# Gate values through a DRAM table filled by GpSimd scatters, in place of one-hot matmuls, in a product-key expert layer

## The edit

The gates of the prompt tokens no longer go through one-hot matmuls. A table of 128 blocks x 128 experts x 256 tokens lies in DRAM and is set to zero in an earlier stage. For each of the two prompt tiles VectorE works out the place of each of the 128 choices of a token (8 heads x 16), sums the gates of equal experts with one accumulating instruction for each choice, and sends repeated choices to a spare block; GpSimd then scatters the 128 columns of the tile into the table, one indirect DMA each. In the V pass the table comes back two blocks at a time and VectorE multiplies the hidden activations with it. The Q, U and V parts are one block of program with unrolled loops; TensorE has four output buffers for the items in place of two; top-k work is interleaved with the splitting of weights by a static clock; residual rows and the norm's weights are loaded in the middle of the V pass; the order of the last three tiles is 2, 0, 1.

Cut to its core, with removed lines left out (they stand in the functions above):

```diff
+        g_dram = nc.dram_tensor("gate_scratch", [NBLK + 1, P, SEQ], F32).ap()
+        zero_g = mask_mem.sb("zero_g", [P, SEQ])
+        g_clear, g_zeroed = sem("g_clear"), sem("g_zeroed")
...
+                sp.wait_ge(g_clear, 1)
+                for n in range(4):
+                    sp.dma_start(g_dram[32 * n:32 * n + 32].rearrange("b p t -> p b t"),
+                                 zero_g[:].unsqueeze(1).to_broadcast([P, 32, SEQ])).then_inc(g_zeroed, 16)
...
+                sp.wait_ge(g_zeroed, 64)
...
+        NQ = 16
         TP = SEQ
...
+        V0 = NQ + NBLK
+        EXP_AFTER = {13: 0, 62: 1, 110: 2}
+        MOVE_AT = 122
+        landed = lambda n: 16 * (n // 4 + 1)
+        row_step = lambda j: 12 + 7 * j // 4
+        ROW_AT = {row_step(j): j for j in range(64)}
...
+                def load(n, src):
                     if n >= 4:
                         sp.wait_ge(t_lo, n - 3)
...
+                    sp.dma_start(wide(raw[n % 4]), src).then_inc(t_in[n % 4], 16)
+                def gate_pair(k):
+                    if k >= 4:
+                        sp.wait_ge(g_used, k - 3)
+                    sp.dma_start(gring[:, k % 4].rearrange("p (b t) -> p b t", b=2),
+                                 g_dram[2 * k:2 * k + 2].rearrange("b p t -> p b t")).then_inc(g_in[k % 4], 16)
+                for n in range(NQ):
+                    load(n, inp["w_q"][n].rearrange("p k n -> p (k n)"))
                     if n == 1:
                         sp.dma_start(keysT, inp["keysT"]).then_inc(keys_in, 16)
...
+                for b in range(NBLK):
+                    if b == MOVE_AT:
+                        sp.wait_ge(idx_ready, 1)
+                        sp.dma_start(idx_v[64:128], idx_u[0:64, 0, 64:128]).then_inc(idx_moved, 16)
+                        sp.dma_start(idx_a[64:128], idx_u[0:64, 1, 64:128]).then_inc(idx_moved, 16)
+                        sp.wait_ge(gate_ready, 1)
+                        sp.dma_start(gate_s[64:128], picked_s[0:64, 2, 64:128]).then_inc(idx_moved, 16)
+                    load(NQ + b, inp["uT"][b].rearrange("p k n -> p (k n)"))
+                for v in range(4):
+                    load(V0 + v, inp["v"][v])
+                for i in range(2):
+                    sp.wait_ge(g_added[i], 16 * P)
+                for k in range(3):
+                    gate_pair(k)
+                for v in range(4, NBLK):
+                    load(V0 + v, inp["v"][v])
+                    if v % 2 == 0 and v < NBLK - 2:
+                        gate_pair(v // 2 + 1)
+                    if v == 40:
+                        sp.wait_ge(c_lo, X2_FREE // 2)
+                        for i, (c0, w) in enumerate(PT):
+                            sp.dma_start(x2[0:w, i], x1_dram[c0:c0 + w]).then_inc(rows_in, 16)
+                        sp.dma_start(nf, inp["norm_f"].to_broadcast([P, D])).then_inc(rows_in, 16)
+                for n, i in enumerate(LAST):
+                    c0, w = PT[i]
+                    sp.wait_ge(y_done, n + 1)
+                    sp.dma_start(out["y"][c0:c0 + w], x2[0:w, i]).then_inc(rows_out, 16)
+                sp.wait_ge(rows_out, 64 + 48)
...
+                for i in range(2):
+                    for g in range(PH):
+                        pool.wait_ge(g_listed[i], g + 1)
+                        for j in range(TOPK * g, TOPK * g + TOPK):
+                            pool.indirect_dma_start(g_rows, bass.IndirectOffsetOnAxis(ap=idx_g[:, i, j:j + 1], axis=0),
+                                                    gates[:, i, j:j + 1], None).then_inc(g_added[i], 16)
                 pool.wait_ge(idx_moved, 48)
...
+                for half in range(2):
+                    pool.wait_ge(hs_out[half], 16 * (NBLK // 16))
+                def gather_act(j):
+                    pool.indirect_dma_start(act_s[:, j:j + 1], None, hs_rows,
+                                            bass.IndirectOffsetOnAxis(ap=idx_a[:, j:j + 1], axis=0)).then_inc(ag_in[j // 16], 16)
+                def gather_v(j):
+                    if j >= 4:
+                        pool.wait_ge(s_added, j - 3)
+                    pool.indirect_dma_start(vg[j % 4], None, v_rows,
+                                            bass.IndirectOffsetOnAxis(ap=idx_v[:, j:j + 1], axis=0)).then_inc(vg_in[j % 4], 16)
+                for j in range(16):
+                    gather_act(j)
+                for j in range(4):
+                    gather_v(j)
+                for j in range(16, 64):
+                    gather_act(j)
+                    if j >= 28 and j % 3 == 0:
+                        gather_v(4 + (j - 30) // 3)
+                for j in range(4 + (63 - 30) // 3 + 1, 64):
+                    gather_v(j)
...
+                def gelu(n):
+                    b = n - NQ
+                    act.wait_ge(t_mm, n + 1)
+                    if b == LOW_B:
+                        act.wait_ge(low_dead, 1)
+                    if b == MID_B:
+                        act.wait_ge(g_listed[0], PH)
+                        act.wait_ge(g_listed[1], PH)
+                    if b == SAMPLE_B:
+                        act.wait_ge(low_dead, 2)
+                    if b == LAST_B:
+                        act.wait_ge(idx_moved, 48)
+                    if b % 8 == 0 and b >= 16:
+                        act.wait_ge(hs_out[b // 8 % 2], 16 * (b // 16))
+                    act.activation(hs[:, b // 8 % 2, b % 8], ph[:, n % 4, TP:NT], ACT.Gelu).then_inc(hs_done, 1)
+                    act.activation(hid[:, b], ph[:, n % 4, 0:TP], ACT.Gelu).then_inc(h_done, 1)
+                    if b % 8 == 7:
+                        act.wait_ge(hs_done, b + 1)
+                        act.dma_start(hs_dram[:, b - 7:b + 1], hs[:, b // 8 % 2]).then_inc(hs_out[b // 8 % 2], 16)
...
+                def coef_high(k):
+                    act.wait_ge(g_used, k + 1)
+                    act.wait_ge(t_mm, V0 + 2 * k - 2 if k >= 2 else V0)
+                    act.activation(ch[k % 2], hflat[:, 2 * TP * k:2 * TP * k + 2 * TP], ACT.Copy).then_inc(c_hi, 1)
+                for n in range(V0 + 2):
+                    high(n)
+                    if 0 <= n - 2 < NQ:
+                        query_out(n - 2)
+                    if 0 <= n - 4 < NQ:
                         scores_out(n - 4)
...
+                    if n - 2 >= NQ:
+                        gelu(n - 2)
+                        if n - 2 - NQ in EXP_AFTER:
+                            exponent(EXP_AFTER[n - 2 - NQ])
+                for v in range(NBLK):
+                    if v % 2 == 0:
+                        coef_high(v // 2)
+                    if v >= 2:
+                        high(V0 + v)
...
+                def block_sum(v):
+                    n, k = V0 + v, v // 2
+                    a_hi, a_lo = (t[k % 2][:, TP * (v % 2):TP * (v % 2) + TP] for t in (ch, cl))
+                    w_hi_, w_lo_ = wide(hi[n % 2]), wide(lo[n % 2])
+                    def product(a, b, i, begin=False, end=False):
+                        for h in range(2):
+                            ins = pe.matmul(acc[:, i, h], a[:, P * i:P * i + P], b[:, 512 * h:512 * h + 512],
+                                            start=begin, stop=end)
+                        return ins
+                    if v == 0:
+                        pe.wait_ge(s_ready, NQ)
+                    pe.wait_ge(c_hi, k + 1)
+                    pe.wait_ge(t_hi, n + 1)
+                    if v == NBLK - 1:
+                        pe.wait_ge(c_lo, k + 1)
+                        pe.wait_ge(t_lo, n + 1)
+                        for i in range(2):
+                            product(a_hi, w_hi_, i)
+                            product(a_lo, w_hi_, i)
+                            product(a_hi, w_lo_, i, end=True).then_inc(y_full14, 1)
+                        return
+                    product(a_hi, w_hi_, 0, begin=v == 0)
+                    product(a_hi, w_hi_, 1, begin=v == 0)
+                    pe.wait_ge(c_lo, k + 1)
+                    product(a_lo, w_hi_, 0)
+                    product(a_lo, w_hi_, 1)
+                    pe.wait_ge(t_lo, n + 1)
+                    product(a_hi, w_lo_, 0)
+                    product(a_hi, w_lo_, 1).then_inc(t_mm, 1)
+                for v in range(NBLK):
+                    if v == NBLK - 4:
+                        pe.wait_ge(both_ready, 1)
+                        pe.wait_ge(s_added, 64)
+                        pe.wait_ge(h_done, NBLK)
+                        for h in range(2):
+                            ins = pe.matmul(psm[0:64, h], both, acc_s[:, 512 * h:512 * h + 512], start=True, stop=True)
+                        ins.then_inc(y_full14, 1)
+                    block_sum(v)
...
+                clock, lows = [0.0], [0]
+                due = lambda n: 3.52 * (n - NQ - 5) - 1.0
+                def low(n):
                     lows[0] += 1
...
+                    dve.wait_ge(t_hi, n + 1)
```

(198 more changed lines are left out.)

543 lines of the change are left out of this document (122 added, 421 removed).

## The program it belongs to

```python
def peer(h, w_q, sub_keys, u_tab, v_tab):        # 8 heads, 128 keys, top 16, 16384 experts
    def block(xb):
        q = (xb @ w_q).reshape(PEER_BLOCK, PEER_HEADS, 2, D_KEY // 2)
        s = jnp.einsum('thpc,pnc->thpn', q, sub_keys).astype(jnp.float32)
        sv, si = lax.top_k(s, PEER_TOPK)
        cand = (sv[:, :, 0, :, None] + sv[:, :, 1, None, :]).reshape(
            PEER_BLOCK, PEER_HEADS, PEER_TOPK * PEER_TOPK)
        best, flat = lax.top_k(cand, PEER_TOPK)
        i1 = jnp.take_along_axis(si[:, :, 0], flat // PEER_TOPK, axis=-1)
        i2 = jnp.take_along_axis(si[:, :, 1], flat % PEER_TOPK, axis=-1)
        idx = i1 * N_KEYS + i2
        gate = jax.nn.softmax(best, axis=-1)
        act = jax.nn.gelu(jnp.einsum('thkd,td->thk', u_tab[idx], xb).astype(jnp.float32),
                          approximate=False)
        coef = (gate * act).astype(xb.dtype)
        return jnp.einsum('thk,thkd->td', coef, v_tab[idx])

x = x + peer(rmsnorm(x, norm2), peer_wq, peer_keys, peer_u, peer_v)
return rmsnorm(x, norm_f), ...
```

## Baseline

| What | before |
|---|---|
| median of 3 runs | 1409.49 us (1393.41 to 1410.26) |
| span of the profiled execution | 1405.5 us |
| device time of the launches, all | 1410.26, 1409.49, 1393.41 us |
| PE busy | 1298.2 us (92%) |
| DVE busy | 1011.3 us (72%) |
| ACT busy | 509.6 us (36%) |
| POOL busy | 213.3 us (15%) |
| first matmul of the query projection | between 420 and 440 us |
| first matmul of the V pass | 1042.6 us |
| end of the chain's last matmul stretch | 1376.4 us |

### Profiler output for the unedited kernel

The page is one execution under the profiler, slowest core; times in us unless marked ns, Lnnn a source line. Parts: engine busy times, 40 slices in busy tenths (PEclk is TensorE's granted clock), DMA queues, the critical chain, the costliest instruction groups (busy, mean ns, idle before and its releaser), DMA issues. The chain is left out here.

```text
span 1405.5 us, 26492 instructions
## 1 busy us (share of the span) xinstructions
PE 1298.2 (92%) x9906; PEld 1148.7 (82%) x9906; DVE 1011.3 (72%) x1880; ACT 509.6 (36%) x859; POOL 213.3 (15%) x180
## 2 busy tenths in 40 slices
PE   6999875889888999999978999999999999999996
PEld 5988742678437999999978999999988888888885
DVE  4466687622434888989876888887865555799997
ACT  4432215221113344343432333332334444444444
POOL 1030111010000000000040000000027720155551
PEclk9999776995798999999999999999999999999999
DMA  6432110300215335554533444443456666799997
GB/s 222 136 119 76 60 70 17 152 4 2 94 38 169 116 115 169 150 158 149 159 120 105 126 129 126 125 127 113 127 168 202 193 193 194 226 378 381 383 394 253
DMA packets 62365, 219.18 MB, mean 156 GB/s; under 512 B 9168, under 2 KB 9728, under 8 KB 61248
## 3 DMA queue, kind: packets, MB, share of 16 engines
q1 hardware_dynamic: 48608, 180.10, 39.4%
q0 software_dynamic: 11360, 33.64, 6.4%
q10 hardware_dynamic: 2304, 4.20, 0.8%
HBM read 207.44 MB, written 10.42 MB: 155 GB/s over the span
## 5 line engine op out<-in xcount | busy, mean ns | idle before, releaser
L1634 ACT ACTIVATE hi<-raw 128x1024 fp32r<-128x1024 f32 x272 | 288.5, 1061 | 568.9 <-PE ph L1761 385.7
L1638 DVE TENSOR_TENSOR lo<-raw,hi 128x1024 fp32r<-128x1024 f32 x272 | 338.4, 1270 | 164.8 <-ACT hi L1634 148.9
L1757 PE MATMUL ph<-xh,hi 128*128 128x320 f32 x1152 | 351.0, 318 | 6.2 <-ACT hi L1634 6.2
L1758 PE MATMUL ph<-xl,hi 128*128 128x320 f32 x1152 | 343.4, 312 | 0.0
L1757 PEld LDWEIGHTS ph<-xh,hi 128*128 128x128 f32 x1152 | 219.7, 191 | 9.2 <-ACT hi L1634 6.5
L1758 PEld LDWEIGHTS ph<-xl,hi 128*128 128x128 f32 x1152 | 219.7, 191 | 0.0
L1761 PE MATMUL ph<-xh,lo 128*128 128x320 f32 x1152 | 194.0, 311 | 10.0 <-DVE lo L1638 10.0
L1761 PEld LDWEIGHTS ph<-xh,lo 128*128 128x128 f32 x1152 | 175.5, 189 | 11.6 <-DVE lo L1638 11.6
L2017 POOL DMA_INDIRECT vg<-in_v,idx_v x64 | 94.5, 1476 | 467.4 <-POOLq L1640 309.4
L2118 PE MATMUL acc<-hi,xh 128*128 128x512 f32 x512 | 137.0, 389 | 3.0 <-ACT hi L1634 3.0
L2118 PE MATMUL acc<-lo,xh 128*128 128x512 f32 x512 | 137.7, 391 | 0.0
(11 more groups left out here) (363 smaller groups left out, 1576.1 us busy)
## 6 DMA issues: line engine op xcount, KB each, us to landing
raw<-in_uT SPq DMA_DIRECT2D x128, 512.0 KB, 3.6
raw<-in_v SPq DMA_DIRECT2D x128, 512.0 KB, 4.1
wraw<-in_w_in SPq DMA_DIRECT2D x30, 512.0 KB, 3.7
raw<-in_w_q SPq DMA_DIRECT2D x16, 512.0 KB, 3.7
wo<-in_w_out SPq DMA_DIRECT2D x4, 1024.0 KB, 11.1
hs_scratch<-hs ACTq DMA_DIRECT2D x16, 256.0 KB, 2.0
sth<-in_state_h SPq DMA_DIRECT2D x1, 2048.0 KB, 8.0
out_hgrn_s<-stn SPq DMA_DIRECT2D x1, 2048.0 KB, 7.5
```

What stands on the lines that cost most here:

```text
L1634: act.activation(wide(hi[slot]), wide(raw[r]), ACT.Copy).then_inc(t_hi, 1)
L1638: dve.tensor_tensor(wide(lo[slot]), wide(raw[r]), wide(hi[slot]), ALU.subtract).then_inc(t_lo, 1)
L1757: pe.matmul(o, hi[slot][:, c], xh[:, c], start=c == 0, stop=False)
L1758: pe.matmul(o, hi[slot][:, c], xl[:, c], start=False, stop=False)
```

## A guess before measuring

TensorE was taken to bound the changed stages, with the V pass waiting for GpSimd's table: V start near 985 us + 350 V pass + 12 tail = 1347 us; predicted 1345 us, range 1290 to 1400.

## Measured

Run time went up by 2.2%.

The change made the kernel slower: 1433.16 us (median of 4 runs, 1424.72 to 1438.79) against 1401.45 us for the kernel before (the three runs above and one more), a ratio of 1.0219 with a 95% interval of 1.0140 to 1.0298: the loss is clear of noise, and its size lies between 1.4 and 3.0%. The profiled execution has a span of 1422.9 us and belongs to the fastest of the four runs, of 1424.72 us.

What follows compares the result with a forecast made beforehand.

Steps and rivals of the forecast that it cites:

- The gain of the U pass: Q and U items on TensorE: some 612 us for 144 items, although 144 x 3.49 is only 503 us.
- VectorE's search for the top 16: Query items: slow while VectorE picks the top 16, one part of the time above 503 us; no size of its own.
- The price of the summing instructions: VectorE's 256 summing instructions, priced as the one-hots at 0.342 us each, 88 us in all.
- the time by which the table is full: GpSimd's scatters: table full 500 to 620 us after the first query item, taken as 555; V starts near 985.
- The two prices in the rows of before: GpSimd indirect DMA: 1.06 us and 0.3 to issue, up to 1.53 beside nearly full VectorE; 256 scatters take 350 to 470.
- the slower outcome: Scatters beside a full VectorE cost well over 2 us, table full some 680 us after first query item: about 1480 us.
- The V pass: V pass: 334 us on the chain, a few us at its ends and 12 for late sample rows, 350 in all.
- The tail: After the V pass: loses the late load of 13 us, so about 12 us are left of 26.
- The start of the queries: The Q and U items start about 430 us, as in the kernel before.

## Review

### Why the prediction was wrong

The forecast was 1345 us, a gain; the kernel took 1433 us, a loss of 2.2%.

The main cause of the measured outcome is the wait of TensorE for the gate table: 74.7 us between the last U matmul, at 962.7 us, and the first V matmul, at 1037.4 us, while GpSimd finished 256 scatters. With half of the scatters left out the wait was 3.8 us and the kernel ran at 0.982 of the time before, where the whole change runs at 1.022. The second cost is the zeroing of the table, which the prediction put at nothing: put alone into the kernel before, it makes that 1.010 of its time (95% interval 1.004 to 1.016).

- **The gain of the U pass was right in kind.** Predicted were 503 us of TensorE work for 144 items of 3.49 us; they took 525 us in place of 610, at 3.51 us an item. Most of the 22 us over is the scores' matmuls of the query items, about 1 us for each of 16, which the product left out: most query items took 4.52 us before and after the change, which the prediction had put down to VectorE's search for the top 16. The price of the summing instructions (0.342 us; measured 0.348) held.
- **The step that failed most is the time by which the table is full: the mechanism was seen, and its size was set too low.** The prediction said that the table is full 500 to 620 us after the first query item and that the V pass can't start before; it went on with 555 us. It was 594 us, and the V pass began after 599.6 us. The first scatter began after 166 us and not 150, and 256 scatters took 428 us, 1.67 us each with the issue, where the sum had 405. This term is 44.6 us of the error of 76 us in the span; the V pass has 26.1, the start of the queries 7.8, and the tail takes 2.6 back. The two prices in the rows of before (1.06 us for a gather beside a light VectorE, 1.53 us beside a full one) were taken as a range to be halved, but all 29 instructions behind the 1.53 us gathered whole rows of V, which is another kind of transfer. What decides is not how full VectorE is, but which instruction runs there: the splitting subtraction, once for each U block, holds one of every two scatters of the U pass by 1.0 us. With its second source moved from SBUF to PSUM and nothing else about the schedule changed, the mean scatter fell from 1.345 to 1.019 us, the wait to 3.8 us and the kernel to 0.9805 of the time before.
- **The range was narrower than its own terms.** With the upper bound of 620 us that the prediction gave, its sum was 430 + 620 + 350 + 12 = 1412 us, no gain at all; the range ended at 1400 us. In the same way the slower outcome was put to scatters of well over 2 us; 1.67 us with the issue were enough, since the table had to be full some 17 us sooner than it was only to break even with the span of before. (With the 680 us named for that outcome the sum is 1472 us, not 1480.)
- **The V pass was sized too low, from a row that holds only part of it.** Predicted were 350 us: 334 us on the chain that ended last, a few at its ends, and 12 us for rows of V that come late. But those 334 us are 1464 of the 1536 matmuls; the whole pass had taken 350.1 us, so nothing was left for late rows. It took 376.1 us. With 48 of the 64 activation gathers left out it took 360.7 us (one run), so that the gathers ahead of the rows cost about 15 us. Some 4.5 us are missing where the residual rows and the norm's weights are loaded in the middle of the pass; that these loads cause it was not tried by itself. After the wait, in which TensorE did nothing, the clock stood at 1.2 of 2.4 GHz (0.50 granted from 980 to 1040 us with 6 matmuls), and the first three groups of four V matmuls took 2.04, 1.91 and 1.74 us in place of 1.10. That is about 1 us more than before, where two groups at the start of the pass took 1.84 and 1.91 us. VectorE kept up: in the later part TensorE ran at 439 matmuls in 100 us against 443 before.
- **The tail came near by luck.** Predicted were 12 us: 26 us behind the chain's matmuls, less a late load of 13 us. It went from 12.8 to 9.4 us. Before, that load ran from 1380.8 to 1393.9 us beside the last V matmuls, which ended at 1392.7 us, so taking it away could not bring 13 us. The 16 us that the prediction's V pass lacked and these 13 us nearly make up for each other.
- **The start of the queries was taken as fixed, and the zeroing as free.** The start moved by 8.2 us in the profile of the change, and by 20 to 26 us in three profiles of kernels made from it. All of them write 16.8 MB of zeros beside a stretch of very small matmuls, and the zeroing alone moved the start by 11 us and the time by 15. In all five profiles with the zeros the same matmul behind that stretch began 20 to 27 us later than before. In the profile of the change and in that of the zeroing alone 12 us of this came back: TensorE's granted clock was 0.99 to 1.00 from 320 to 360 us, while the kernel before and the other three had the lower level (0.50) for some 50 us in that part. Why is not shown. At a clock like that of before, those three profiles suggest 20 to 26 us for the zeros, not 11 (an estimate).

### What to carry to other kernels

When work goes from a bound engine to an idle one, follow the new chain to the point where the bound engine needs its result, and put the upper bound of its length, not the middle, against that point: here 85 us were saved on TensorE's items, and 72 us came back as a wait. The price of a GpSimd DMA is to be taken beside the very VectorE instructions that will run with it. And a large write to clear a buffer is not free where the queues look idle: see what else, such as a stretch of very small instructions, lives on them.

### What the runs showed of the hardware

A GpSimd indirect DMA of 128 elements took 0.96 us, and 1.95 us when a VectorE instruction of 1.23 us with two SBUF sources had begun 0.10 us before it; with one of the sources in PSUM it stayed at 0.96 us. All 96 of these DMAs that took over 1.5 us in the profile of the change ended 0.83 to 0.84 us after the end of the VectorE instruction that they met, up to 3.06 us beside one of 2.28 us. A long instruction alone doesn't do it: a reduction of 2.27 us with one source left a DMA at 0.96 us. Nor does a full VectorE: beside back-to-back instructions of 0.35 us with two SBUF sources it took 0.96 to 1.06 us. VectorE's searches didn't hold it; in the profile of the change:

```profile
882.97 1.23 DVE L1926 TENSOR_TENSOR lo<-raw,hi 128x1024 fp32r<-128x1024 f32 x1 [0.33 <-ACT hi L1774]
883.07 1.95 POOL L1740 DMA_INDIRECT gate_scratch<-gring  x1 [0.30 <-issue]
...
885.33 0.95 POOL L1740 DMA_INDIRECT gate_scratch<-gring  x1 [0.30 <-issue]
885.41 0.75 DVE L1973 MAX8 hid<-rows_v 64x8 f32<-64x256 f32 x2
```

The Trainium skill, "GPSIMD Engine Reference", section "8. Key points", says that GpSimd shares its SBUF interfaces with VectorE, with contention when a VectorE instruction has two SBUF inputs. The trace agrees: 1.95 against 0.96 us.

With DMA engines filled by a write of 16.8 MB in packets of 1 KB, TensorE took 378 small matmuls in 20 us where it had taken 673, and nearly the same count (380) in every profile with that write, at a granted clock from 0.57 to 0.83.
